# Sample attention: value pages awaited chunk by chunk, a quarter of them issued by another queue, first pages asked for one stage earlier

## The chip, the core and the metric

The program runs on one core of one Trainium2 chip. The metric is the device time of one execution in microseconds, taken as the median of several runs.

A core has TensorE (PE in the profile; its weight loads are PEld), VectorE (DVE), ScalarE (ACT), GpSimd (POOL) and SyncE (SP). SP, ACT and POOL can issue DMA transfers, each on a queue of its own. SP's queue is q1, ACT's is q10 and POOL's is q0.

## The reference

One decoder layer is computed for a prompt of 1024 tokens and for a decode group of 8 sequences with 8 new tokens each. The layer has three branches (an HGRN2 scan, an S5 scan, and sparse attention with compressed, selected and window parts), a gated merge and a SwiGLU block. The change touches only the sparse attention of the decode group. Its past is 4096 tokens, held in pages of 128 tokens that a page table names:

```python
past = {"kv": cache_nsa_kv[l, page_table].reshape(dec_b, n_past, 4, NSA_KV, HEAD_DIM), ...}
k_cmp = rms_norm(compress(full[:, :, 0], ...), qkn[1])
o_cmp, p_cmp = attend_dense(q, k_cmp, v_cmp, dist_c, dist_c >= 0, rel_bias)
idx = select_blocks(p_cmp.sum(axis=2), qpos, n_sel)
o_sel = sel_attend(q, qpos, idx, kb, vb, rel_bias)      # keys full[:, :, 2], values full[:, :, 3]
o_win, _ = attend_dense(q, buf[:, :, 0], buf[:, :, 1], dist_w, ..., rel_bias)
o_c = g[:, :, 0] * o_cmp + g[:, :, 1] * o_sel + g[:, :, 2] * o_win
```

The kernel computes the selected part over all 32 pages of a sequence with a mask on the blocks that were not selected, so every key page and every value page of all 8 sequences is read.

## The kernel before

The stages run one after the other: projections, HGRN, compress, sample attention, prompt attention, trunk. Each stage ends with a barrier of all engines, and its semaphores are cleared there.

**The end of the compress stage.** SP works through one list of its own: the window outputs (L1114 to L1116, which copy 4 MB from DRAM to DRAM), `load_queries` (eight transfers into `q_diag`, L1083, and two into `new_k`, L1085), then the first 8 key pages of the next stage (`sa.load_page`, L873), the first window (`sa.load_window`, L870), and the stores of `v_out` (L1126) and `kt_out` (L1128). It then waits for the two stores to land, and the stage ends. POOL's last work of the stage is to pair pages and to store rows.

**The sample attention stage.** It works through four pairs of sequences (`NP2` = 4, p = 0 to 3). For each pair there are 64 key pages and 64 value pages of 64 KB. The key pages of a pair come in 8 chunks (`NCK`), each with 4 pages of both sequences (h = 0, 1). They go into a ring of 32 pages, which is 4 chunks; a page's slot is free once TensorE has transposed it.

- TensorE does, for each chunk, 8 transposes (`turn_keys`, L1692) and 4 score matmuls (`key_scores`, L1717). After the 8 chunks of pair p it runs `selected(p - 1)`: it transposes the probabilities (L1765) and multiplies them with the value pages (L1784), in 8 chunks and a last one for the new tokens; each raises `os_part`. After pair 3 come `selected(2)` and `selected(3)`.
- SP issues three of every four key pages in groups of three, each group led by a read of three page numbers from the table in SBUF (`page_ids`, L803, a TENSOR_LOAD). A group waits until the ring slots are free (`turned`).
- ACT issues every fourth key page (`load_fourth`), and copies transposed keys and probabilities out of PSUM.
- POOL issues all value pages (L1569), in groups of four with one read of the table. Two buffers, for even and odd pairs, hold 64 pages each; from p = 2 on a chunk waits for `os_part` of pair p - 2.
- `selected(p)` waits for all 64 value pages of its pair at once (`v_in[p % 2]`).
- At the start ACT issues eight page loads and three small transfers and then takes the exponential of the gates; VectorE waits for it before its first scores. In every pair ACT takes `selected_exp(p)` ahead of `window_keys(p + 1)` and `keys(p + 1, 0)`.
- Behind its last key page SP loads the first tensors of the prompt stage.

Of the kernel before, what the change touches and what calls it, by code (L numbers as in the profile page):

```python
# [5 lines left out]
F32 = mybir.dt.float32  # L6
I32 = mybir.dt.int32
ACT = mybir.ActivationFunctionType
# [3 lines left out]
P = 128  # L12
# [844 lines left out]
class SampleFirst:  # L857
# [4 lines left out]
    def __init__(self, nc, new_sem):  # L862
        at = nc.alloc_sbuf_tensor_at
        self.k_pages = at("sa_k_pages", [P, self.RING, P], F32, offset=CompressFirst.PAGES)
        self.win = at("sa_win", [P, 2, 2, 4, 256], F32, offset=CompressFirst.PAIRED)
        self.k_in, self.win_in = [new_sem(f"sa_k_in{n}") for n in range(self.RING)], [new_sem("sa_win_in0"), new_sem("sa_win_in1")]
# [88 lines left out]
def compress_stage(nc, cache, page_table, tok, weights, cc, w2_in, qk_norm, mean_in, ident_in, rep_in, pick_in, rel_ext, onehot,  # L955
# [44 lines left out]
    with ExitStack() as ctx:  # L1000
# [49 lines left out]
        def _(sp):  # L1050
# [68 lines left out]
            for h in range(2):  # L1119
                ids = page_ids(nc, table, h * NPG, 4, ENG.SP, cache.shape[0])  # L1120
                for a in range(4):
                    sa.load_page(sp, cache, ids[a], 4 * h + a)
# [13 lines left out]
        def _(pool):  # L1136
# [13 lines left out]
            for b in range(SB + 1):  # L1150
# [9 lines left out]
                if b == 0:  # L1160
                    pool.memset(st.q_diag[:], 0.0).then_inc(pad_set, 1)

# [289 lines left out]
def sample_attention_stage(nc, cache, win_cache, qkv, overlap_in, st, sa, pa, pa_ins, last_sample, out_t):  # L1452
# [14 lines left out]
    with ExitStack() as ctx:  # L1467
# [6 lines left out]
        v_first = sb("v_pages0", [P, 2, NPG, P])  # L1474
# [4 lines left out]
        v_pages = (v_first, sb("v_pages1", [P, 2, NPG, P]))  # L1479
# [21 lines left out]
        k_in, win_in, v_in = sa.k_in, sa.win_in, [sem("v_in0"), sem("v_in1")]  # L1501
# [24 lines left out]
        def _(sp):  # L1526
            for p in range(NP2):
# [4 lines left out]
                for n in range(NCK):  # L1532
                    for h in range(2):
                        if p == 0 and n == 0:
                            continue
# [5 lines left out]
                        for a in range(3):  # L1541
                            sa.load_page(sp, cache, ids[a], 4 * m + a)
            heads_t, tok, copies, copies_w, kt_cmp, v_cmp = pa_ins
            sp.wait_ge(blk_mm, NP2)
# [16 lines left out]
        def _(pool):  # L1561
            for p in range(NP2):
                for n in range(NCK):
                    if p >= 2:
                        pool.wait_ge(os_part, (p - 2) * NT + n + 1)
                    for h in range(2):
                        ids = page_ids(nc, table, (2 * p + h) * NPG + 4 * n, 4, ENG.Pool, cache.shape[0])
                        for a in range(4):
                            pool.dma_start(v_pages[p % 2][:, h, 4 * n + a], cache[ids[a]][:, 384:512]).then_inc(v_in[p % 2], 16)  # L1569
# [5 lines left out]
        def _(act):  # L1575
# [7 lines left out]
            load_fourth(1)  # L1583
# [3 lines left out]
            for m in range(2, RING // 8):  # L1587
                load_fourth(m)
            act.wait_ge(gates_set, 1)
            act.activation(gates[:], gates[:], ACT.Exp, scale=-1.0).then_inc(gate_exp, 1)  # L1590
# [52 lines left out]
            for p in range(NP2):  # L1643
                c = cols[:, p % 2]
                act.wait_ge(cs_neg, p + 1)
# [10 lines left out]
                selected_exp(p)  # L1656
                if p + 1 < NP2:
                    window_keys(p + 1)
                    keys(p + 1, 0)
                if p >= 1:  # L1660
                    copy_out(p - 1)
# [6 lines left out]
        def _(pe):  # L1668
# [101 lines left out]
            def selected(p):  # L1770
# [3 lines left out]
                pe.wait_ge(v_in[p % 2], 2 * NPG * 16 * (p // 2 + 1))  # L1774
                pe.wait_ge(rep_copied, min(p + 2, NP2))
                for n in range(NT):
                    if n + 2 < NT:
                        turn_probs(p, n + 2)
                    pe.wait_ge(copied, nth[("prob", p, n)] + 1)
                    for a in range(4 if n < NT - 1 else 1):  # L1780
# [42 lines left out]
        def _(dve):  # L1823
# [7 lines left out]
            dve.wait_ge(gate_exp, 1)  # L1831
            dve.tensor_scalar(gates[:], gates[:], 1.0, None, ALU.add)
            dve.drain()
            dve.reciprocal(gates[:], gates[:])
# [16 lines left out]
            for p in range(NP2):  # L1851
# [19 lines left out]
                for n in range(NCK):  # L1871
# [7 lines left out]
                    if n == 0:  # L1879
# [5 lines left out]
                        dve.scalar_tensor_tensor(out=cmp_s[:], in0=cmp_s[:], scalar=TINY, in1=cmp_s[:], op0=ALU.is_ge, op1=ALU.mult).then_inc(cs_norm, 1)  # L1885
                    if n == 1:
# [1491 lines left out]
```

## Time and profile before

| | us |
|---|---|
| median of 3 runs | 2897.32 (2896.13 to 2905.93) |
| the profiled execution | 2891.28 |
| its span, first to last instruction | 2889.8 |
| compress stage ends, sample stage begins (TensorE's first work at) | 1259.17 |
| sample stage: TensorE's last instruction begins | 1462.31 |

Times in the rows are microseconds from the start of the span unless they say ns. A `q` behind an engine's name is its instruction sequencer, which issues the DMA transfers. A row of a timeline gives the start, the duration, the engine, the line, the operation, what it writes and reads, its shape, the number of merged instructions, and in brackets the idle time before it with what ended it.

### The profile page before, as it was taken

To read this page: it belongs to the slowest core of one execution; us is meant where nothing else is said; L and a number is where in the kernel's file an instruction comes from. 1 tells how busy PE (TensorE), PEld (TensorE's weight loads), DVE (VectorE), ACT (ScalarE), POOL (GpSimd) and SP (SyncE) were. 2 spreads that over 40 slices of the span, in tenths; PEclk is the share of its full clock that TensorE was granted. 3 is DMA by queue.
4 is the path that set the end of the run, shared out by engine and by line. 5 is a ranking of instruction groups with operands and counts; after the bars stand their busy time and mean duration, and the time that the engine had idled before them with its cause. 6 is when DMAs were issued, how large, how long until landed. Compare 5 with 4: busy or idle time off the path is not lost. (4 is left out here: it accounts for less than half of the span.)

```text
span 2889.8 us, 46533 instructions
## 1 busy us (share of the span) xinstructions
PE 2765.3 (96%) x17082; PEld 2545.3 (88%) x17082; DVE 1297.9 (45%) x3015; ACT 821.9 (28%) x1546; POOL 410.1 (14%) x554
## 2 busy tenths in 40 slices
PE   6999999999999899978889999999999999999999
PEld 5898899999998777754578888799999999999999
DVE  7555411443544676425546665545443321233321
ACT  4221111121121454434446665422321110111100
POOL 2111000222221443147700000000000000000000
PEclk8999999999999899989989999999999999999999
DMA  3222122231332788767811120433211123111122
GB/s 133 93 77 77 63 94 86 103 114 54 120 144 70 220 237 241 222 173 218 218 41 46 52 83 23 165 136 141 90 44 44 44 76 107 73 44 44 46 102 92
DMA packets 195302, 307.07 MB, mean 106 GB/s; under 512 B 42609, under 2 KB 148144, under 8 KB 192904
## 3 DMA queue, kind: packets, MB, share of 16 engines
q1 hardware_dynamic: 156804, 223.69, 24.4%
q0 software_dynamic: 19696, 60.97, 6.0%
q10 hardware_dynamic: 18644, 20.41, 2.3%
q8 instruction: 87, 1.43, 0.2%
q14 instruction: 71, 0.58, 0.1%
HBM read 239.72 MB, written 79.29 MB: 110 GB/s over the span
## 5 line engine op out<-in xcount | busy, mean ns | idle before, releaser
L2832 PE MATMUL tr_ps<-tr_act_in_r,tr_w_hi 128*128 128x364 f32 (+1 forms) x2496 | 485.1, 330 | 0.0
L2832 PEld LDWEIGHTS tr_ps<-tr_act_in_r,tr_w_hi 128*128 128x128 f32 x2496 | 426.8, 189 | 0.0
L2832 PE MATMUL tr_ps<-tr_wide_r,tr_w_hi 128*128 128x364 f32 (+1 forms) x1632 | 316.1, 329 | 0.0
L2832 PEld LDWEIGHTS tr_ps<-tr_wide_r,tr_w_hi 128*128 128x128 f32 x1632 | 277.5, 188 | 0.0
L2832 PE MATMUL tr_ps<-tr_act_in_r,tr_w_r 128*128 128x364 f32 (+1 forms) x1248 | 276.8, 330 | 0.0
L2832 PEld LDWEIGHTS tr_ps<-tr_act_in_r,tr_w_r 128*128 128x128 f32 x1248 | 218.1, 189 | 0.5 <-issue 0.5
L64 PE MATMUL hg_ps<-tokens_hi,gw_lo 128*128 128x364 f32 (+1 forms) x576 | 197.1, 342 | 8.7 <-ACT hg_g_stage L2415 5.1
L65 PE MATMUL hg_ps<-tokens_r,gw_hi 128*128 128x364 f32 (+1 forms) x576 | 192.7, 334 | 0.0
L66 PE MATMUL hg_ps<-tokens_hi,gw_hi 128*128 128x364 f32 (+1 forms) x576 | 192.3, 334 | 0.0
L2832 PE MATMUL tr_ps<-tr_wide_r,tr_w_r 128*128 128x364 f32 (+1 forms) x816 | 180.2, 329 | 0.0
L2932 ACT ACTIVATE tr_w_hi<-tr_w 128x1024 fp32r<-128x1024 f32 (+2 forms) x76 | 88.8, 1169 | 298.0 <-DMA tr_w<-w_down_in 184.7
L3033 DVE TENSOR_TENSOR tr_w_r<-tr_w,tr_w_hi 128x1024 fp32r<-128x1024 f32 (+2 forms) x76 | 103.7, 1364 | 145.8 <-ACT tr_w_hi L2932 145.3
L64 PE MATMUL np_ps<-wt_hi,tokens_r 128*128 128x388 f32 (+1 forms) x432 | 150.6, 349 | 15.8 <-DVE tokens_r L606 15.8
L1569 POOL DMA_DIRECT2D sa_v_pages<-cache_in x256 | 139.4, 545 | 90.9 <-issue 81.2
L65 PE MATMUL np_ps<-np_wt_r,tokens_hi 128*128 128x388 f32 (+1 forms) x432 | 147.5, 341 | 0.0
L66 PE MATMUL np_ps<-wt_hi,tokens_hi 128*128 128x388 f32 (+1 forms) x432 | 147.1, 341 | 0.0
L2832 PEld LDWEIGHTS tr_ps<-tr_wide_r,tr_w_r 128*128 128x128 f32 x816 | 141.4, 188 | 0.1
L1426 DVE TENSOR_TENSOR cc_raw_lo<-cc_ps,cc_raw_hi 128x256 fp32r<-128x256 f32 x264 | 98.1, 417 | 93.0 <-ACT cc_raw_hi L1235 92.8
L64 PE MATMUL cc_ps<-cc_raw_hi,cw_w_lo 128*128 128x512 f32 (+1 forms) x288 | 124.0, 431 | 3.8 <-DVE cc_raw_lo L1426 3.8
L1235 ACT ACTIVATE cc_raw_hi<-cc_ps 128x256 fp32r<-128x256 f32 x264 | 87.0, 386 | 130.4 <-PE cc_ps L1273 130.3
L64 PEld LDWEIGHTS hg_ps<-tokens_hi,gw_lo 128*128 128x128 f32 x576 | 111.3, 193 | 13.4 <-ACT hg_g_stage L2415 4.5
L2415 ACT ACTIVATE hg_g_stage<-hg_ps 128x364 f32<-128x364 f32 (+1 forms) x72 | 33.5, 471 | 283.0 <-PE hg_ps L66 283.0
(515 smaller groups left out, 5230.9 us busy)
## 6 DMA issues: line engine op xcount, KB each, us to landing
cc_pages<-cache_in SPq DMA_DIRECT2D x256, 128.0 KB, 3.3
tr_w<-w_gate_up_in SPq DMA_DIRECT2D x44, 512.0 KB, 3.3
sa_v_pages<-cache_in POOLq DMA_DIRECT2D x256, 64.0 KB, 2.7
proj_feat<-hg_g_stage POOLq DMA_DIRECT2D x24, 544.0 KB, 4.0
tr_act_in<-proj_feat SPq DMA_DIRECT2D x24, 544.0 KB, 5.4
sa_k_pages<-cache_in SPq DMA_DIRECT2D x194, 64.0 KB, 2.8
gw<-w_gates_in SPq DMA_DIRECT2D x24, 512.0 KB, 3.5
tr_w<-w_down_in SPq DMA_DIRECT2D x16, 704.0 KB, 4.0
```

The lines of the kernel that those rows point to most:

```text
L64: pe.matmul(out, w_lo, x_hi, start=first, stop=False)
L65: pe.matmul(out, w_hi, x_lo, start=False, stop=False)
L66: return pe.matmul(out, w_hi, x_hi, start=False, stop=last)
L1235: last = act.activation(raw_hi[:, i % 2, g, :, 32 * m:32 * m + 32].rearrange("p j (u c) -> p u j c", u=2), ps[:, at % 4, :].rearrange("p ( ...
L1426: last = dve.tensor_tensor(dst, ps[:, at % 4, :].rearrange("p (u g c j) -> p u g j c", u=2, g=2, c=16)[:, :, g], hi, ALU.subtract)
L1569: pool.dma_start(v_pages[p % 2][:, h, 4 * n + a], cache[ids[a]][:, 384:512]).then_inc(v_in[p % 2], 16)
L2415: act.activation(g_stage[:, s, a:z], ps[:, 5 + c, 0:z - a], ACT.Copy).then_inc(g_copied, 1)
L2832: last = pe.matmul(ps[:, 3 * bs + c, 0:z - a], wp, xp[:, a:z], start=(k == 0 and n == 0), stop=(k == len(tiles) - 1 and n == 2))
L2932: act.activation(w_hi[:, s, 0:n], w[:, s, 0:n], ACT.Copy).then_inc(w_hi_set, 1)
L3033: dve.tensor_tensor(w_lo[:, s, 0:n], w[:, s, 0:n], w_hi[:, s, 0:n], ALU.subtract).then_inc(w_split, 1)
```

## The change

The value pages are counted on one semaphore per buffer and chunk, and `selected` waits chunk by chunk. From p = 1 on POOL issues three of every four value pages, and SP issues the fourth, two for each chunk, behind the six key pages of that chunk; from p = 2 on SP waits for `os_part` of pair p - 2 before each. At the end of the compress stage SP asks for the first 32 key pages (was 8), in place, ahead of the window load and of the stores of `v_out` and `kt_out`; POOL, once the transposes of sample 7 are done, asks for the first 32 value pages (sequence 0), for which `v_first` gets a fixed address. In the sample stage SP then starts with chunk 4 and POOL with sequence 1. ACT's six early fourth pages go away. The exponential of the gates moves behind `keys(0, 0)`, VectorE finishes the gates in chunk 2 of pair 0, and in pair 0 ACT takes the window and first keys of pair 1 ahead of `selected_exp(0)`. SP waits for the last value pages before it loads the tensors of the prompt stage.

```diff
@@ class SampleFirst
+        self.v_first = at("sa_v_pages0", [P, 2, PAST // P, P], F32, offset=CompressFirst.PAIRED + 4 * 2 * 2 * 4 * 256)
+        self.v_in = [[new_sem(f"sa_v_in{x}_{n}") for n in range(PAST // BANK)] for x in range(2)]
@@ compress_stage, block.sync
             sp.wait_ge(paired_set, NU * SB + PU)
-            for h in range(2):
-                ids = page_ids(nc, table, h * NPG, 4, ENG.SP, cache.shape[0])
+            for m in range(sa.RING // 4):
+                ids = page_ids(nc, table, m % 2 * NPG + 4 * (m // 2), 4, ENG.SP, cache.shape[0])
                 for a in range(4):
-                    sa.load_page(sp, cache, ids[a], 4 * h + a)
+                    sa.load_page(sp, cache, ids[a], 4 * m + a)
             sp.wait_ge(tr, nth[("unit", NST - 1, groups[NST - 1] - 1)] + 1)
             sa.load_window(sp, win_cache, 0)
@@ compress_stage, block.gpsimd
+            pool.wait_ge(tr, nth[("unit", 2 * SB - 1, groups[2 * SB - 1] - 1)] + 1)
+            for n in range(NPG // 4):
+                ids = page_ids(nc, table, 4 * n, 4, ENG.Pool, cache.shape[0])
+                for a in range(4):
+                    pool.dma_start(sa.v_first[:, 0, 4 * n + a], cache[ids[a]][:, 384:512]).then_inc(sa.v_in[0][n], 16)
@@ sample_attention_stage, block.sync
                     for h in range(2):
-                        if p == 0 and n == 0:
+                        if p == 0 and n < RING // 8:
                             continue
...
+                    if p >= 1:
+                        for h in range(2):
+                            if p >= 2:
+                                sp.wait_ge(os_part, (p - 2) * NT + n + 1)
+                            page, = page_ids(nc, table, (2 * p + h) * NPG + 4 * n + 3, 1, ENG.SP, cache.shape[0])
+                            sp.dma_start(v_pages[p % 2][:, h, 4 * n + 3], cache[page][:, 384:512]).then_inc(v_fourth[p % 2][n], 16)
             heads_t, tok, copies, copies_w, kt_cmp, v_cmp = pa_ins
+            for n in range(NCK):
+                sp.wait_ge(v_in[1][n], 6 * 16 * (NP2 // 2))
+                sp.wait_ge(v_fourth[1][n], 2 * 16 * (NP2 // 2))
@@ block.gpsimd
-                    for h in range(2):
-                        ids = page_ids(nc, table, (2 * p + h) * NPG + 4 * n, 4, ENG.Pool, cache.shape[0])
-                        for a in range(4):
-                            pool.dma_start(v_pages[p % 2][:, h, 4 * n + a], cache[ids[a]][:, 384:512]).then_inc(v_in[p % 2], 16)
+                    for h in range(p == 0, 2):
+                        own = 4 if p == 0 else 3
+                        ids = page_ids(nc, table, (2 * p + h) * NPG + 4 * n, own, ENG.Pool, cache.shape[0])
+                        for a in range(own):
+                            pool.dma_start(v_pages[p % 2][:, h, 4 * n + a], cache[ids[a]][:, 384:512]).then_inc(v_in[p % 2][n], 16)
@@ block.scalar
-            load_fourth(1)
...
-            for m in range(2, RING // 8):
-                load_fourth(m)
-            act.wait_ge(gates_set, 1)
-            act.activation(gates[:], gates[:], ACT.Exp, scale=-1.0).then_inc(gate_exp, 1)
...
             for p in range(NP2):
                 c = cols[:, p % 2]
+                if p == 0:
+                    act.wait_ge(gates_set, 1)
+                    act.activation(gates[:], gates[:], ACT.Exp, scale=-1.0).then_inc(gate_exp, 1)
...
-                selected_exp(p)
+                    selected_exp(p)
                 if p + 1 < NP2:
                     window_keys(p + 1)
                     keys(p + 1, 0)
+                if p == 0:
+                    selected_exp(p)
@@ block.tensor, selected(p)
-                pe.wait_ge(v_in[p % 2], 2 * NPG * 16 * (p // 2 + 1))
...
                     pe.wait_ge(copied, nth[("prob", p, n)] + 1)
+                    if n < NCK:
+                        loads = p // 2 + 1
+                        pe.wait_ge(v_in[p % 2][n], 16 * (6 * loads + 2 * (p % 2 == 0)))
+                        if p >= 1:
+                            pe.wait_ge(v_fourth[p % 2][n], 32 * (p // 2 + p % 2))
```

VectorE's four gate instructions move from ahead of its first scores into chunk 2 of pair 0.

## Rows read from the trace of the kernel before

**Rows 1.** POOL's timeline in the sample stage, first two groups and the end.
```profile
1260.35 2.34 POOL L1569 DMA_DIRECT2D sa_v_pages<-cache_in  x4 [49.05 <-issue]
1263.09 2.31 POOL L1569 DMA_DIRECT2D sa_v_pages<-cache_in  x4 [0.41 <-issue]
...
1441.61 0.12 POOL L1572 MEMSET pa_kc_t<- 128x2 f32 x1
```

**Rows 2.** TensorE's waits in the sample stage: total us, times, longest.
```profile
PE sa_ps L1692 <- DMA sa_k_pages<-cache_in: 12.7, 18, 2.1
PE sa_ps L1710 <- ACT sa_win_kt L1601: 12.6, 2, 8.0
PE sa_ps L1765 <- DMA sa_v_pages<-cache_in: 9.2, 1, 9.2
```

**Rows 3.** TensorE's timeline, six places of the sample stage.
```profile
1260.90 1.91 PE L1692 MATMUL sa_ps<-st_ident,sa_k_pages 128*128 128x128 f32 x8
...
1334.13 0.44 PE L1692 MATMUL sa_ps<-st_ident,sa_k_pages 128*128 128x128 f32 x2 [0.95 <-DMA sa_k_pages<-cache_in]
...
1339.22 1.09 PE L1784 MATMUL sa_ps<-sa_v_pages,sa_probs_t 128*64 128x128 f32 x16
...
1420.38 1.08 PE L1717 MATMUL sa_ps<-sa_keys_t,st_q_diag 128*64 128x512 f32 x4
...
1446.58 1.11 PE L1765 MATMUL sa_ps<-st_ident,sa_scores 128*128 128x128 f32 x4 [9.23 <-DMA sa_v_pages<-cache_in]
...
1462.31 0.30 PE L1792 MATMUL sa_ps<-st_ident,sa_out_rows 128*64 128x128 f32 x1 [1.27 <-DVE sa_out_rows L1848]
```

**Rows 4.** SP's timeline: the end of the compress stage.
```profile
1202.44 41.92 SPq L1083 DMA_DIRECT2D st_q_diag<-heads_t  x8
...
1247.80 4.37 SPq L873 DMA_DIRECT2D sa_k_pages<-cache_in  x8
1252.22 0.98 SPq L870 DMA_DIRECT2D sa_win<-win_cache_in  x2
...
1253.75 0.36 SPq L1128 DMA_DIRECT2D cmp_kt<-cc_kp  x1
```

**Rows 5.** SP's waits from 1245 to 1470 us: total us, times, longest.
```profile
SPq L803 <- PE sa_ps L1692: 9.5, 12, 3.0
...
SPq L1000 <- DMA cmp_kt<-cc_kp: 3.7, 1, 3.7
SPq L803 <- PE sa_ps L1765: 1.7, 3, 0.7
SPq L803 <- PE sa_ps L1682: 1.2, 2, 0.6
```

**Rows 6.** SP's timeline in the sample stage, key pages of the first and last pair.
```profile
1260.18 31.60 SPq L873 DMA_DIRECT2D sa_k_pages<-cache_in  x42
...
1374.61 40.55 SPq L873 DMA_DIRECT2D sa_k_pages<-cache_in  x48
```

**Rows 7.** Table reads (L803) of SP, ACT and POOL: ns min/median/max.
```profile
L803 SPq TENSOR_LOAD <-st_table x62: 664/670/857, 1259.1 to 1412.9; - x62
...
L803 ACTq TENSOR_LOAD <-st_table x62: 271/277/563, 1259.1 to 1404.9; - x62
...
L803 POOLq TENSOR_LOAD <-st_table x64: 316/319/530, 1259.1 to 1437.3; - x64
...
L803 SPq TENSOR_LOAD <-st_table x1: 303/303/303, 1249.8 to 1249.8; - x1
```

**Rows 8.** ACT's timeline: one pair of single-page loads, each with its read.
```profile
1290.05 1.18 ACTq L873 DMA_DIRECT2D sa_k_pages<-cache_in  x2
```

**Rows 9.** DMA issues in the sample stage: count, KB each, median us to landing.
```profile
sa_k_pages<-cache_in SPq DMA_DIRECT2D x186, 64.0 KB, 2.8
```

**Rows 10.** Windows: busy us of PE, PEld, DVE, ACT, POOL; granted clock; DMA share, GB/s.
```profile
1225.00:1250.00 25.00, 24.54 (x173) 21.67 (x171) 7.96 (x14) 9.86 (x18) 0.00 (x0) 1.00 0.45 89
...
1270.00:1300.00 30.00, 24.78 (x129) 12.49 (x127) 10.90 (x32) 9.60 (x20) 23.50 (x45) 0.84 0.82 235
```

More of the change, by code:

```diff
@@ L1473, in sample_attention_stage @@
         sb("win_at", [P, 2, 2, 4, 256])
-        v_first = sb("v_pages0", [P, 2, NPG, P])
+        sb("v_pages0_at", [P, 2, NPG, P])
         keys_t = sb("keys_t", [P, 2, 2, BANK])
@@ L1478, in sample_attention_stage @@
         sb("k_pages_at", [P, (CompressFirst.PAGES - nc.sbuf_base) // 4 + RING * P])
-        v_pages = (v_first, sb("v_pages1", [P, 2, NPG, P]))
+        v_pages = (sa.v_first, sb("v_pages1", [P, 2, NPG, P]))
         scores = sb("scores", [R2, 2, KEYS])
@@ L1500, in sample_attention_stage @@
         gates_set, gate_exp = sem("gates_set"), sem("gate_exp")
-        k_in, win_in, v_in = sa.k_in, sa.win_in, [sem("v_in0"), sem("v_in1")]
+        k_in, win_in, v_in = sa.k_in, sa.win_in, sa.v_in
+        v_fourth = [[sem(f"v_fourth{x}_{n}") for n in range(NCK)] for x in range(2)]
         turned, copied = sem("turned"), sem("copied")
@@ L1830, in _ @@
             dve.tensor_scalar(cmp_bias[:, 0:CMP_FAR], cmp_bias[:, 0:CMP_FAR], near[:, 0:1], None, ALU.add)
[L1831 to L1834, printed above, removed]
             dve.drain()
@@ L1885, in _ @@
                         dve.scalar_tensor_tensor(out=cmp_s[:], in0=cmp_s[:], scalar=TINY, in1=cmp_s[:], op0=ALU.is_ge, op1=ALU.mult).then_inc(cs_norm, 1)
+                    if p == 0 and n == 2:
+                        dve.wait_ge(gate_exp, 1)
+                        dve.tensor_scalar(gates[:], gates[:], 1.0, None, ALU.add)
+                        dve.drain()
+                        dve.reciprocal(gates[:], gates[:])
+                        dve.drain()
                     if n == 1:
```

## The prediction

> **What bounds the kernel now.** I read POOL's and TensorE's timelines of the sample stage first, then TensorE's waits, then SP's timeline and waits, because the change moves work between queues in this stage and in the 60 us ahead of it. Everything outside it is left as it is. The page's chain of the last end was no help: it covers only the last stage.
>
> The stage lasts from 1259.1 to 1462.6, 203.5 us [rows 3]. POOL issues value pages with hardly a gap from 1260.35 to 1441.6: a group of four takes 2.74 us, and 64 groups fill 181 us [rows 1]. At the end `selected(3)` has to wait 9.2 us for its last page [rows 2], and TensorE goes on at 1446.58 [rows 3]. So POOL sets the end today.
>
> SP is nearly as full, and that is what the reader should see. Its key pages start at 1260.18 and end at 1374.61 + 40.55 = 1415.2 [rows 6], 156.1 us after the start of the stage. In that time it waits only 9.5 + 1.7 + 1.2 = 12.4 us for ring slots [rows 5]. What is left, 143.7 us, is issuing: 62 groups of three with a table read of 0.67 us each [rows 7] and three window loads of 0.98 us [rows 4], so a group costs (143.7 - 2.9) / 62 = 2.27 us. TensorE's 18 waits for key pages, 12.7 us [rows 2], show the other side: the keys come just in time or late.
>
> The end of the compress stage belongs to SP too. Its ten small loads hold it to 1247, then come 8 key pages in 4.37 us, the window, and at 1253.75 the `kt_out` store [rows 4]. SP then waits for that store to land [rows 5], and the barrier follows. Whatever SP issues between 1247 and 1253 moves the start of the next stage one for one.
>
> **The change, part by part.** I follow SP, since the sum below shows that it sets the end afterwards.
>
> *24 more key pages ahead of the barrier.* The 8 issues of today hold one inner table read of 0.30 us [rows 7], so an issue is (4.37 - 0.30) / 8 = 0.51 us [rows 4]. 24 issues and 6 reads are 12.3 + 1.8 = 14.1 us. Behind them on SP stand the window load and both stores, and behind those the barrier: nothing covers this, and the stage starts 14.1 us later. TensorE has nothing to do meanwhile.
>
> *32 value pages on POOL at about 1220 to 1243.* POOL is idle for the 49 us before 1260.35 [rows 1], so the issues are free. Their 2.1 MB use the same DMA engines as SP's backlog (eight transfers hold SP for 41.9 us [rows 4]). From below this costs nothing, as the DMA share from 1225 to 1250 is only 0.45; from above it is the whole transfer, 2.1 MB at the 235 GB/s of a busy stretch, 8.9 us [rows 10]. I take 2 us, near the lower end, because more than half the engines' time is free. The Trainium skill's page "DMA: Bandwidth & Descriptors", section on queues, rings and completion order, says that an engine takes turns between the queues that have work for it, a packet at a time; no row here shows the turns, and if SP's backlog gave up a full share, the upper bound would be the price.
>
> *SP's stream in the stage.* Eight groups remain in pair 0 and 48 in pairs 1 to 3: 56 x 2.27 = 127.1 us; windows 2.9 us. New are 48 single value pages, 46 of them ahead of the last key page. The trace has none on SP; ACT's are the nearest rows: a one-number read takes 0.28 us [rows 7], and two issues with a read between them 1.18 us [rows 8], so with the other read and some register work two cost 1.6 us, 0.8 each (0.28 + 0.51 = 0.79 gives the same). 46 x 0.8 = 36.8 us. From below it is the issue alone, 0.51 (13.3 us less); from above SP's own read of three numbers, 0.67 + 0.51 = 1.18 (17.5 us more). I take 0.8, since SP's read of four, 0.30 [rows 7], is as short as ACT's of one.
>
> The Trainium skill's same page, in its table of latencies and other measured facts, gives a register load from a tensor a floor of about 600 ns. The rows disagree for one number and for four and come near it for three; by the page a single would cost 0.32 us more and 46 of them 14.7 us.
>
> New waits: SP's first group now needs a ring slot from chunk 0, whose transposes end at 1262.81 [rows 3], 3.7 us after the start. At pairs 2 and 3 the first single waits for chunk 0 of `selected(p - 2)`, which TensorE reaches only behind the last keys of pair p - 1. From the last key group of a pair this takes landing 2.8 us [rows 9], the last transposes 1.0, and from their end to the end of value chunk 0 1340.31 - 1334.57 = 5.7 us [rows 3]: 9.5 us. SP has work for 1.6 + 0.98 + 4.5 = 7.1 us meanwhile, so it stands for 2.4 us, twice 4.8 us; queued behind are the next pair's key groups.
>
> The old 12.4 us of ring waits vanish, as SP is now always behind. The stream is 127.1 + 2.9 + 36.8 + 3.7 + 4.8 = 175.3 us instead of 156.1: **19.2 us longer**.
>
> *Behind the last key page.* Today 47.4 us follow to the end (1415.2 to 1462.6), 9.2 of them the wait for values. The last values now come early (POOL has 48 pages a pair, 33 to 40 us, in a pair that takes SP 50 us), so 38.2 us follow: **9.2 us back**.
>
> *ACT's and VectorE's reorder.* It removes the 4.6 and 8.0 us in which TensorE waits for `win_kt` [rows 2]. I cost it at nothing: TensorE reaches pair 1 sooner and waits there for SP. Without that cover it would be worth 12.6 us.
>
> *TensorE.* Two more waits per value chunk, and a lower clock where it idles: with waits the granted clock is 0.84 from 1270 to 1300 [rows 10]. Only what follows the last key page counts. I take 2 us, between 0 and 6.
>
> **Sum** 14.1 + 2 + 19.2 - 9.2 + 2 = **28.1 us slower**. Against the profiled execution, 2891.3, that is 2919.4. The median of the runs shown, 2897.3, lies 6.0 us above it, so I predict **2925 us**, 1.0% slower. (0.5% is 14.5 us, about what a measurement of this kernel can tell from no change.)
>
> **Rivals.** *The read on SP is dear.* If a single pays the long read of 0.67 us, the sum grows by 17.5 to 45.6 us: 2943. For it: all 62 reads of SP in the stage are that long; against it: those are of three numbers, and SP's of four was 0.30 [rows 7]. The skill's floor of 600 ns on the page named above would give nearly this. Chance 0.12.
>
> *SP's backlog gives way to the early value pages.* The term of 2 becomes 8.9: 2932. For it: SP is held by that backlog [rows 4]; against it: the share of 0.45 [rows 10]. Chance 0.10.
>
> *The moves pay for each other.* If a single costs only its issue, with the read hidden, the sum is 28.1 - 13.3 = 14.8; without the two terms of 2 it is 11: about 2908 to 2912, hardly to be told from no change. For it: only that the rows of singles come from ACT and not from SP. Chance 0.10.
>
> *Faster: TensorE sets the pace.* If SP kept ahead, TensorE would lose its waits for keys, `win_kt` and values, 12.7 + 12.6 + 9.2 = 34.5 us [rows 2], and 34.5 - 14.1 - 2 = 18 us would be won: 2879. It decides once SP's last key page comes about 9 us earlier in the stage than now, which takes a single of 0.8 - 28.1 / 46 = 0.19 us. An issue without a read is 0.51 [rows 4]. So the size of the removed waits speaks for it and the count of SP's issues against. Chance 0.08.
>
> The forecast itself holds the remaining 0.60. The cases above 0.5% slower are the forecast, the dear read and the backlog: 0.82; within: 0.10; faster: 0.08. The range leaves out the faster case at the bottom and the sum of dear read and backlog at the top: **2907 to 2946**.
>
> **What the profile of the changed kernel would show.** `kt_out` is issued at about 1270 and TensorE's sample stage starts at about 1275. SP's one-number reads take about 0.28 us; a chunk of pair 1 takes SP about 2 x 2.27 + 1.6 = 6.1 us. SP's waits on transposes fall to about 4 us, and two waits of some 2 us on value chunks appear. TensorE's wait for value pages is gone, and its waits for key pages are several times 12.7 us. POOL has gaps of many microseconds. The forecast is wrong if SP shows long idle waits in pairs 1 to 3, if the stage does not start late, or if the last key page is issued less than 10 us later after the start than now.

## The result and the profile after

The changed kernel takes 2938.15 us (median of 4 runs, 2937.57 to 2939.67) against 2897.34 us (4 runs, 2896.13 to 2905.93): a ratio of 1.0143, 95% interval 1.0123 to 1.0163. That is 40.8 us more in the medians, where 28 were forecast. The profiled executions differ by 46.3 us, 2937.57 against 2891.28.

A stage is counted here from TensorE's first instruction in it to its first in the next. In us:

| kernel | compress | sample | prompt | trunk |
|---|---|---|---|---|
| before | 304.2 | 205.9 | 340.2 | 1084.5 |
| after | 320.4 | 224.6 | 348.0 | 1085.3 |

The two stages that the change touches account for 16.2 + 18.7 = 34.9 us. Another 7.8 us lie in the prompt stage, whose code is the same. The remaining 3.6 us are 2.8 ahead of the compress stage and 0.8 in the trunk.

SP's timeline of after, from the end of the compress stage to the last key page; it answers to [rows 4, 6]:

```profile
1251.96 18.91 SPq L875 DMA_DIRECT2D sa_k_pages<-cache_in  x32
1270.93 0.97 SPq L872 DMA_DIRECT2D sa_win<-win_cache_in  x2
...
1272.44 0.36 SPq L1130 DMA_DIRECT2D cmp_kt<-cc_kp  x1
...
1340.61 3.67 SPq L875 DMA_DIRECT2D sa_k_pages<-cache_in  x6
1344.78 1.16 SPq L1556 DMA_DIRECT2D sa_v_pages<-cache_in  x2
1346.83 3.67 SPq L875 DMA_DIRECT2D sa_k_pages<-cache_in  x6
...
1457.95 4.37 SPq L875 DMA_DIRECT2D sa_k_pages<-cache_in  x6
```

The early key block holds SP for 18.97 us up to the window load, where it held it for 4.42. The `kt_out` store, which the barrier waits for, moves behind it to 1272.44. A chunk in which SP does not stand, its six key pages and two value pages, takes 1346.83 - 1340.61 = 6.22 us. The last key issue ends at 1457.95 + 4.37 = 1462.32.

SP's waits of after from 1245 to 1510 (total us, times, longest), answering to [rows 5]:

```profile
SPq L803 <- PE sa_ps L1710: 9.3, 12, 3.8
SPq L803 <- PE sa_ps L1806: 6.3, 4, 3.5
SPq L1002 <- DMA cmp_kt<-cc_kp: 3.7, 1, 3.7
```

The second row is new: SP waiting for a value chunk to be multiplied before it may overwrite it. The first is as large as its counterpart of before, 9.5 us, although the ring is now asked for later. A wait that is listed need not be time in which SP stood: in the trace SP's instructions stand apart only in the first of these twelve waits and in two of the four of the second row. The part on the prediction takes this up, for that is where the forecast went astray.

TensorE's waits of after from 1270 to 1505, answering to [rows 2]:

```profile
PE sa_ps L1700 <- PEq L99: 25.0, 1, 25.0
PE sa_ps L1710 <- DMA sa_k_pages<-cache_in: 21.9, 33, 2.5
...
PE sa_ps L1814 <- DVE sa_out_rows L1866: 2.5, 2, 1.3
```

The 25.0 us are the barrier. The wait for value pages at the end of the stage is gone, and so is the one for `win_kt`; that for key pages grew from 12.7 to 21.9 us. TensorE's timeline of after, the beginning and the end of the sample stage, answering to [rows 3]:

```profile
1278.16 1.94 PE L1700 MATMUL sa_ps<-st_ident,sa_win 128*128 128x128 f32 x8 [25.05 <-PEq L99]
...
1499.89 0.30 PE L1814 MATMUL sa_ps<-st_ident,sa_out_rows 128*64 128x128 f32 x1 [1.27 <-DVE sa_out_rows L1866]
...
1502.78 0.44 PE L2081 MATMUL pa_ps<-pa_ks_t_r,pa_q_s 128*128 128x128 f32 x1 [2.59 <-PEq L99]
```

POOL's timeline of after, answering to [rows 1]: the first early value group, and two later ones.

```profile
1224.56 2.33 POOL L1168 DMA_DIRECT2D sa_v_pages<-cache_in  x4 [10.55 <-issue]
...
1362.79 1.72 POOL L1587 DMA_DIRECT2D sa_v_pages<-cache_in  x3 [20.90 <-issue]
...
1418.20 1.72 POOL L1587 DMA_DIRECT2D sa_v_pages<-cache_in  x3 [14.49 <-issue]
```

POOL, which had hardly a gap before, now stands for 20.90 and 14.49 us at a time. It is no longer the engine that sets the end.

SP's and POOL's table reads of after (ns min/median/max): SP's for two singles, SP's for two groups of three, POOL's for its groups of three.

```profile
L803 SPq TENSOR_LOAD <-st_table x2: 279/279/279, 1344.3 to 1345.1; - x2
...
L803 SPq TENSOR_LOAD <-st_table x2: 672/673/674, 1339.8 to 1342.0; - x2
...
L803 POOLq TENSOR_LOAD <-st_table x47: 727/731/743, 1302.7 to 1456.7; - x47
```

A read of three numbers is the dear one, on POOL too: its reads of four took 319 ns in the median [rows 7], its new reads of three take 731.

### The profile page after: what moved, and what is told of

Read it like the earlier page. It is cut to its first block and busy times, and to the rows that moved or that the text cites. A ratio compares the mean times of both kernels' runs of the same rounds, so it can differ in the third digit from the quotient of the medians.

```text
span 2936.0 us, 46616 instructions
## 1 busy us (share of the span) xinstructions
PE 2803.7 (95%) x17082; PEld 2564.5 (87%) x17082; DVE 1298.7 (44%) x3015; ACT 823.8 (28%) x1546; POOL 382.5 (13%) x506
## 5 line engine op out<-in xcount | busy, mean ns | idle before, releaser
L65 PE MATMUL np_ps<-np_wt_r,tokens_hi 128*128 128x388 f32 (+1 forms) x432 | 147.7, 342 | 0.0
L64 PEld LDWEIGHTS hg_ps<-tokens_hi,gw_lo 128*128 128x128 f32 x576 | 111.3, 193 | 12.7 <-POOLq L94 3.9
L65 PEld LDWEIGHTS hg_ps<-tokens_r,gw_hi 128*128 128x128 f32 x576 | 111.2, 193 | 0.0
```

The source lines that it names most:

```text
L64: pe.matmul(out, w_lo, x_hi, start=first, stop=False)
L65: pe.matmul(out, w_hi, x_lo, start=False, stop=False)
```

## The experiments

All kernels below compute everything the reference asks for. Each was compared with runs of the kernel before on the same chip. Stage lengths in us; the time is a median where more than one run is named.

| run | compress | sample | last key page issued after stage start | prompt | time, ratio |
|---|---|---|---|---|---|
| before | 304.2 | 205.9 | 155.7 | 340.2 | 2891.28 profiled |
| after | 320.4 | 224.6 | 183.1 | 348.0 | 2938.15, 1.0143 |
| before_again | 302.4 | 204.7 | 153.1 | 347.1 | 2895.33 (1 run) |
| pool_alone | 319.7 | 190.6 | 140.8 | 343.6 | 2905.74 (10), 1.0028 [1.0002, 1.0053] |
| two_singles | 322.0 | 258.6 | 217.2 | 343.3 | 2966.73 (1) |
| keys_late | 304.9 | 233.7 | 196.2 | 340.2 | 2922.03 (1) |
| read_four | 321.6 | 204.3 | 164.2 | 350.5 | 2913.76 (1) |
| pool_keys_plain | 308.3 | 222.2 | 181.4 | 348.1 | 2922.41 (1) |
| values_early_read4 | 306.7 | 195.5 | 143.0 | 343.6 | 2890.58, 0.9978 [0.9961, 0.9996] |
| pool_keys | 307.4 | 188.0 | 147.7 | 354.3 | 2892.89 (7), 0.9972 [0.9943, 1.0002] |
| pool_keys_again | 305.5 | 187.3 | 145.2 | 346.9 | 2884.06 (11), 0.9962 [0.9946, 0.9978] |
| pool_keys_alone4 | 307.4 | 186.1 | 127.0 | 352.4 | 2879.56 (6), 0.9943 [0.9926, 0.9960] |
| wait_last | 307.5 | 169.8 | 127.3 | 358.7 | 2870.23 (6), 0.9915 [0.9890, 0.9939] |

**before_again**: the kernel before, unchanged, to see whether the 7.8 us of the prompt stage belong to the change.

> The kernel before once more, for a second trace of it. The first two traces give the prompt stage 340.2 us before and 348.0 us after the change, though no instruction of that stage was changed; in it TensorE's granted clock falls to half in 2 stretches before and in 5 after. If the longer prompt stage comes from the change (what SyncE loads late for it), this run shows 340 us again within 1 us, and so will every run of the kernel before. If it only depends on where the clock's falls happen to lie, the stage can come out anywhere between 340 and 350 us here, and its length goes with the number of half-clock stretches, about 4 us for each. The compress stage should take 304.2 and the sample stage 205.9 us, as in the first trace, within 2 us.

The prompt stage took 347.1 us here, with the code that took 340.2 in the first trace. Windows over the whole prompt stage of before, before_again and after (stretch; its length, busy us of PE, PEld, DVE, ACT, POOL; granted clock; DMA share, GB/s):

```profile
1465.11:1805.31 340.20, 321.48 (x2288) 292.26 (x2289) 210.99 (x1066) 204.48 (x609) 6.44 (x8) 0.94 0.15 49
```
```profile
1462.12:1809.24 347.12, 328.90 (x2288) 298.72 (x2289) 211.38 (x1066) 204.72 (x609) 6.44 (x8) 0.92 0.15 48
```
```profile
1502.78:1850.73 347.95, 329.76 (x2288) 299.35 (x2289) 211.77 (x1066) 204.55 (x609) 6.45 (x8) 0.92 0.15 48
```

VectorE and ScalarE are busy for the same time in all three; only TensorE's busy time grows, by 7 to 8 us, with a granted clock of 0.92 for 0.94, that is, with more of the stage spent at 1.2 GHz and not at 2.4. Added up over the stage, the time at 1.2 GHz is 37.5 us in three stretches in before (the expectation counts two), 54.4 us in four in before_again and 57.8 us in after. The kernel before alone thus spans nearly the whole 7.8 us, and they are not shown to be a price of the change. Measured against this trace the difference is 2937.57 - 2895.33 = 42.2 us: 18.0 in the compress stage, 19.9 in the sample stage, 0.9 in the prompt stage, and the rest around them, close to the 40.8 of the medians.

**pool_alone**: POOL issues all value pages again, SP none. Everything else of the change stays.

```diff
-                        own = 4 if p == 0 else 3
+                        own = 4
...
-                    if p >= 1:
-                        for h in range(2):
-                            if p >= 2:
-                                sp.wait_ge(os_part, (p - 2) * NT + n + 1)
-                            page, = page_ids(nc, table, (2 * p + h) * NPG + 4 * n + 3, 1, ENG.SP, cache.shape[0])
-                            sp.dma_start(v_pages[p % 2][:, h, 4 * n + 3], cache[page][:, 384:512]).then_inc(v_fourth[p % 2][n], 16)
```

> The changed kernel without SyncE's single value pages: GpSimd issues all of them, as before, and everything else stays. Theory (SyncE's stream sets the sample stage): 46 singles of 0.83 us (38 us) and the two stalls on value chunks (6 us) leave SyncE's stream, its last key page is issued about 140 us after the start instead of 184, 38 us follow, and the stage takes about 181 us instead of 224.6. The compress stage keeps its 320 us. In all 44 us less than the changed kernel, and some 9 us less than the kernel before (plus or minus 8 for the clock in the prompt stage). Rival (the value pages were the bound and stay it, since GpSimd again issues 192 of them in the stage behind its waits): the stage falls to no less than 203 us and the total stays above the kernel before. Rival (the 64 pages asked for early are what slows the change): the stage stays near 225 us.

The last key page came 140.8 us after the start of the stage, so the 46 singles ahead of it cost 183.1 - 140.8 = 42.3 us of SP's stream, their waits included. The run also weighs the key groups by themselves. Its stream holds 56 of them, the windows (2.9) and the first ring wait (3.7). With the last issue's 0.4 us, a group is (141.2 - 2.9 - 3.7) / 56 = 2.40 us on average, where the forecast has 2.27, by which the last page would have come at about 133. A group that nothing disturbs still takes 2.28 us in this trace, from one read to the next; 4.6 us of the stream are key page issues that last longer than their usual 0.333 us, and in two further waits SP stood for 1.1 us. The stage became shorter by 34.0 us, less than the 42.3, and ended at 190.6, not at the 181 expected. What took the place of the key pages was a wait at the end. TensorE's waits, then SP's, of this run:

```profile
PE sa_ps L1804 <- DVE sa_out_rows L1856: 11.5, 2, 10.2
```
```profile
SPq L1552 <- DMA sa_v_pages<-cache_in: 22.6, 3, 11.1
```

SP's new wait for the last value pages stands ahead of its loads for the prompt stage, and now it is long. VectorE prepares those prompt keys before it turns to `sa_out_rows`, and TensorE waits for VectorE. The last experiment takes this up.

**two_singles**: SP issues two of every four value pages, POOL the other two.

```diff
-                        own = 4 if p == 0 else 3
+                        own = 4 if p == 0 else 2
...
                         for h in range(2):
-                            if p >= 2:
-                                sp.wait_ge(os_part, (p - 2) * NT + n + 1)
-                            page, = page_ids(nc, table, (2 * p + h) * NPG + 4 * n + 3, 1, ENG.SP, cache.shape[0])
-                            sp.dma_start(v_pages[p % 2][:, h, 4 * n + 3], cache[page][:, 384:512]).then_inc(v_fourth[p % 2][n], 16)
+                            for a in (2, 3):
+                                if p >= 2:
+                                    sp.wait_ge(os_part, (p - 2) * NT + n + 1)
+                                page, = page_ids(nc, table, (2 * p + h) * NPG + 4 * n + a, 1, ENG.SP, cache.shape[0])
+                                sp.dma_start(v_pages[p % 2][:, h, 4 * n + a], cache[page][:, 384:512]).then_inc(v_fourth[p % 2][n], 16)
```

> The suspected cost doubled: SyncE issues two of every four value pages from pair 1 on, GpSimd the other two. Theory: 48 more singles of 0.83 us lengthen the sample stage by 38 to 40 us, to about 264 us; the compress stage stays at 320 us. Rival (the singles are hidden and the stage is long for another reason, late values or the clock): it stays within 5 us of 224.6, or gets shorter as GpSimd has less to do.

The stage grew by 34.0 us and the last key page moved by 34.1, though POOL had a third fewer pages to issue from pair 1 on. The end follows SP's count of issues, not POOL's. SP's timeline of this run, one chunk with four singles:

```profile
1342.77 3.67 SPq L875 DMA_DIRECT2D sa_k_pages<-cache_in  x6
1346.94 2.79 SPq L1557 DMA_DIRECT2D sa_v_pages<-cache_in  x4
1350.63 3.67 SPq L875 DMA_DIRECT2D sa_k_pages<-cache_in  x6
```

The chunk takes 7.86 us for 6.22, so one more single costs (7.86 - 6.22) / 2 = 0.82 us where SP does not stand. Of the 48 more, 46 stand ahead of the last key page, and its 34.1 us are 0.74 each. That is less than 0.82, since SP's two stops for value chunks in after, 3.5 and 2.2 us, are gone here.

**keys_late**: the 24 additional early key pages are taken out of the compress stage and issued first thing in the sample stage, in the same groups of four.

```diff
-            for m in range(sa.RING // 4):
+            for m in range(2):
...
-                        if p == 0 and n < RING // 8:
+                        if p == 0 and n == 0:
                             continue
...
-                        ids = page_ids(nc, table, (2 * p + h) * NPG + 4 * n, 3, ENG.SP, cache.shape[0])
-                        for a in range(3):
+                        own = 4 if p == 0 and n < RING // 8 else 3
+                        ids = page_ids(nc, table, (2 * p + h) * NPG + 4 * n, own, ENG.SP, cache.shape[0])
+                        for a in range(own):
```

> The part with the early key pages undone: SyncE asks for 8 key pages at the end of the compress stage, as before, and for the other 24 at the start of the sample stage, in groups of four. Theory (the 24 pages are on SyncE's path in either place): the compress stage gets 14.5 us shorter (about 306 us), the sample stage 14.6 us longer less the 3.8 us in which SyncE waits for its first ring slot (about 235 us), the sum 4 us less. Rival (they are only in the way ahead of the barrier, and the pages would be hidden in the sample stage): the compress stage is 14.5 us shorter and the sample stage stays at 225 us. Rival (asking early is a gain that the singles cover up): the sum is longer by several us.

The compress stage is back at 304.9, and the sample stage has grown by 9.1 to 233.7. SP's timeline of this run at the boundary:

```profile
1255.00 0.97 SPq L872 DMA_DIRECT2D sa_win<-win_cache_in  x2
...
1256.53 0.36 SPq L1130 DMA_DIRECT2D cmp_kt<-cc_kp  x1
1262.57 34.08 SPq L875 DMA_DIRECT2D sa_k_pages<-cache_in  x48
```

With the key block out of the way `kt_out` is issued 15.9 us earlier than in after (15.2 counted from the start of the compress stage), and the compress stage is 15.5 us shorter. The early value pages are still in this run, so their price for the compress stage is here the 0.7 to 2.5 us by which its 304.9 stands above the two traces of before (304.2 and 302.4). The work itself is only moved along SP's queue: compress and sample together are 538.6 us against 545.0, so in these two traces asking early cost 6.4 us more than asking late.

**read_four**: every read of three page numbers, on SP and on POOL, reads four and leaves the last unused.

```diff
-                        ids = page_ids(nc, table, (2 * p + h) * NPG + 4 * n, 3, ENG.SP, cache.shape[0])
+                        ids = page_ids(nc, table, (2 * p + h) * NPG + 4 * n, 4, ENG.SP, cache.shape[0])
...
-                        ids = page_ids(nc, table, (2 * p + h) * NPG + 4 * n, own, ENG.Pool, cache.shape[0])
+                        ids = page_ids(nc, table, (2 * p + h) * NPG + 4 * n, 4, ENG.Pool, cache.shape[0])
```

> The changed kernel with one size changed: wherever SyncE or GpSimd reads three page numbers for a group of three pages in the sample stage, it reads four and leaves the last unused. Theory (the stage is SyncE's stream of issues and reads): its reads of three take 0.67 us, of four 0.30 us, and 56 groups get 0.37 us shorter each: 20.7 us less in the sample stage, about 204 us instead of 224.6; compress stage 320 us. Rival (the reads are long in this stage whatever they read, or are hidden behind issues): the reads stay at 0.67 us, or the stage stays at 225 us.

The stage fell to 204.3, by 20.3 us. The table reads of this run in the sample stage, SP's and POOL's:

```profile
L803 SPq TENSOR_LOAD <-st_table x104: 271/297/476, 1274.9 to 1437.4; - x104
...
L803 POOLq TENSOR_LOAD <-st_table x56: 314/318/327, 1272.0 to 1429.8; - x56
```

56 reads on SP became 0.37 us shorter each, 20.7 us in all, and the stage gave back almost the whole of it. That SP's stream sets the end of the sample stage is shown from this side too, by a cut that leaves the count of transfers as it is.

**pool_keys_plain**: the 24 additional early key pages are issued by POOL, ahead of its early value pages, and counted on semaphores of their own, one for each group of four.

```diff
-            for m in range(sa.RING // 4):
+            for m in range(2):
...
+            pool.wait_ge(paired_set, NU * SB + PU)
+            for m in range(2, sa.RING // 4):
+                ids = page_ids(nc, table, m % 2 * NPG + 4 * (m // 2), 4, ENG.Pool, cache.shape[0])
+                for a in range(4):
+                    pool.dma_start(sa.k_pages[:, 4 * m + a], cache[ids[a]][:, 256:384]).then_inc(sa.k_early[m - 2], 16)
```

> The changed kernel with the 24 early key pages issued by GpSimd instead of SyncE, ahead of its early value pages, on semaphores of their own; SyncE again issues 8 at the end of the compress stage. The sample stage is as in the changed kernel. Theory (in the changed kernel these issues were slow only because SyncE's stores and the barrier stood behind them, and GpSimd is idle there): the compress stage takes 305 us instead of 320.4, the sample stage 224.6, 15 us less in all. Rival (the early transfers themselves delay SyncE's backlog, whoever issues them): the compress stage stays above 312 us.

The compress stage fell from 320.4 to 308.3, and the sample stage stayed near its 224.6, at 222.2. So most of the price in the compress stage was the queue that asks, not the asking: the same 24 transfers ahead of the same barrier cost 12.1 us less from an engine that has nothing else to do there. They are also asked for earlier, by POOL from 1214.05 on and by SP in after from 1251.96. Of the price 3.4 us more than in keys_late remain. They go with SP's eight query loads, which hold it for 47.2 us here and 44.7 there; that the early pages cause this is not shown by these two traces alone.

**values_early_read4**: of the change only the early value pages, the waits by chunk, SP's wait for the last value pages and the new order on ACT and VectorE stay. It is keys_late and pool_alone together, with SP's reads of four.

> Of the change only the waits by chunk, the 32 early value pages and the order of ACT and the gates are kept: no early key pages beyond 8, no value pages on SyncE; and SyncE reads four numbers for its groups. Theory: compress stage 305 us; SyncE's stream shrinks to about 127 us, so GpSimd's value pages set the end, the last of them issued at about 162 us after the start as in the run with GpSimd alone, and the stage takes 185 to 191 us, 15 to 20 us less than before the change. Rival (a kernel without SyncE's help stays bound by SyncE or TensorE): above 200 us.

195.5, some 5 us above the upper end of what was expected; TensorE's longest wait for `sa_out_rows` is 15.9 us here, the same wait as in pool_alone. The ratio of 0.9978 [0.9961, 0.9996] is just below one: with SP's added issues away, the rest of the change, helped by the shorter reads, no longer costs anything.

**pool_keys** and **pool_keys_again**: early key pages on POOL, reads of four, and SP keeps one value page of eight. The second run is the same kernel, executed more often.

```diff
-                        for h in range(2):
-                            if p >= 2:
...
+                        if p >= 2:
+                            sp.wait_ge(os_part, (p - 2) * NT + n + 1)
+                        page, = page_ids(nc, table, (2 * p + 1) * NPG + 4 * n + 3, 1, ENG.SP, cache.shape[0])
+                        sp.dma_start(v_pages[p % 2][:, 1, 4 * n + 3], cache[page][:, 384:512]).then_inc(v_fourth[p % 2][n], 16)
```

> A version drawn from the theory: the 24 early key pages on GpSimd ahead of the early value pages, reads of four numbers, and SyncE takes one value page of every eight (24 instead of 48), GpSimd the rest. Theory: compress stage 305 us; SyncE's last key page at 134 to 140 us, GpSimd's last value page at 145 to 152 us, sample stage about 176 us against 205 before the change; in all 25 to 30 us faster than the kernel before, with 8 us of play from the clock in the prompt stage. Rival (TensorE or the transfers set a floor near 190 us): the sample stage stays at 190 us or more.

> The version with one value page of eight on SyncE once more, in more rounds. Theory: compress and sample stage together 495 us, within 3 us, as in its first trace, against 507 to 510 in the two traces of the kernel before, so 12 to 15 us faster but for the prompt stage, which came out between 340 and 354 us in kernels that do not differ in it. Rival (the gain is taken back by the prompt stage because of what is loaded for it late): the prompt stage is again near 354 us.

188.0 and 187.3 us, not the 176 expected and near the figure of a floor, but not by a floor: the prompt stage begins 40.3 and 42.2 us behind SP's last key page, as it did in after (41.5). SP's list still set the end, and it was longer than I had reckoned; its last key page came at 147.7 and 145.2. The prompt stage took 354.3 us in the first trace and 346.9 in the second, so the same kernel varies there by 7.4 us.

**pool_keys_alone4**: as pool_keys, but SP issues no value page at all.

> The version with early key pages on GpSimd and reads of four, but with no value pages on SyncE at all. Theory: compress stage 307 us; SyncE's last key page at 125 to 140 us; GpSimd's last value page at about 162 us, so the values set the end again and the sample stage takes 188 to 191 us, as in the run where GpSimd issued all value pages, against 188.0 where SyncE took one in eight. In all 10 to 16 us faster than the kernel before. Rival (SyncE's 24 singles and their stalls were what held that version at 188): clearly below 185 us.

SP's last key page came 18 to 21 us earlier than in the two runs above, and the stage became only 1 to 2 us shorter. Here there is a floor, and the rows name it: TensorE's and SP's waits, and VectorE's and SP's timelines.

```profile
PE sa_ps L1813 <- DVE sa_out_rows L1865: 22.4, 2, 21.2
```
```profile
SPq L1558 <- DMA sa_v_pages<-cache_in: 32.9, 3, 21.4
```
```profile
1433.87 1.23 DVE L1953 CAST pa_kw_hi<-pa_kw_t 128x2048 fp32r<-128x2048 f32 x1 [20.10 <-DMA pa_kw_t<-heads_t]
```
```profile
1425.91 1.25 SPq L920 DMA_DIRECT2D pa_kw_t<-heads_t  x2
```

Read from the bottom: SP issues the load of `pa_kw_t` only at 1425.91, after standing 32.9 us in its wait for the last value pages. VectorE is idle for 20.10 us until that load lands and casts it at 1433.87. The rows of `sa_out_rows` come behind that cast on VectorE, and TensorE waits 21.2 us for them. The stage came out 2 us below what was expected, but the cause is not the expected one, POOL's value pages: TensorE has multiplied the last of them by 1427.4, more than 21 us before its next work.

**wait_last**: the kernel above with SP's wait for the value pages behind the loads of the prompt stage that do not need it.

```diff
-            for n in range(NCK):
-                sp.wait_ge(v_in[1][n], 8 * 16 * (NP2 // 2))
...
                 sp.dma_start(pa.v_all[:, n], qkv[0:TP, c:c + P].rearrange("(n p) c -> p n c", p=P)).then_inc(pa.values_in, 16)
+            for n in range(NCK):
+                sp.wait_ge(v_in[1][n], 8 * 16 * (NP2 // 2))
```

> The version without value pages on SyncE, with one line moved: SyncE's new wait for the last value pages stands behind the loads of the prompt stage's tensors instead of ahead of them (those loads write other places than the value pages that are waited for). In the version before it SyncE sat 21.4 us in that wait, VectorE 20 us for the keys that it then loaded, and TensorE 21.2 us for VectorE's last rows. Theory: this chain goes, and the sample stage takes 165 to 170 us instead of 186.1, with the compress stage at 307 us; in all 1.0 to 1.3% faster than the kernel before. Rival (GpSimd's last value page at 158 us sets the end in any case, as thought so far): the stage stays above 180 us.

169.8 us, 16.3 less for one wait moved. TensorE's waits in the stage and its last steps, then POOL's last value group:

```profile
PE sa_ps L1711 <- DMA sa_k_pages<-cache_in: 5.0, 11, 1.0
PE sa_ps L1813 <- DVE sa_out_rows L1865: 2.5, 2, 1.3
```
```profile
1425.13 1.09 PE L1805 MATMUL sa_ps<-sa_v_pages,sa_probs_t 128*64 128x128 f32 x16 [0.51 <-DMA sa_v_pages<-cache_in]
...
1430.64 0.45 PE L2080 MATMUL pa_ps<-pa_ks_t_r,pa_q_s 128*128 128x128 f32 x1 [2.48 <-PEq L99]
```
```profile
1417.35 2.31 POOL L1585 DMA_DIRECT2D sa_v_pages<-cache_in  x4 [0.22 <-issue]
```

POOL issues the last value group at 1417, and TensorE waits 0.51 us for it at 1425: both come to their end nearly together. POOL's last value page is issued 158.8 us after the start of the stage here and in pool_keys_alone4, so it was not what held that kernel at 186.1. At 0.9915 [0.9890, 0.9939], 2870.23 us against 2893.18 on the same chip, this version beats both kernels. It keeps of the change the early pages (all but 8 keys on POOL), the waits by chunk and the new order on ACT. It also has the reads of four, which are no part of the change; what they alone would give the kernel before was not tried.

## Why the prediction was right, and which term was too small

**Bound.** The forecast said that SP's list of issues would set the end in place of POOL's. That is shown by three runs that change SP's list alone or nearly so: two_singles +34.0 us in the stage for +34.1 at the last key page, read_four -20.3 for 20.7 us of reads, and pool_alone -34.0. POOL had less to do in the first and more in the last, so its list does not explain them.

**Compress stage.** Forecast 14.1 for the issues and 2 for the contention, 16.1 in all. The key block grew by 18.97 - 4.42 = 14.55 us, and the stage by 16.2 (18.0 against before_again). keys_late and values_early_read4 have the early value pages and no early key pages beyond 8; they stand 0.7 to 4.3 us above the two traces of before, and the 2 us lie between. In all runs with the early value pages SP's eight query loads hold it for 43.9 to 47.2 us, against 41.9 and 40.6 in the two of before. Both terms stand.

**Singles.** Forecast 1.6 us for two; an unstalled chunk took 6.22 for the forecast 6.14, and a read of one number 0.279 us for 0.28. A single that nothing disturbs takes 0.84 us in the trace of after. The dear read falls with that. The Trainium skill's page "DMA: Bandwidth & Descriptors", section "Latency and other measured facts", states a floor of about 600 ns for such a load; the reads of one number (279 ns) and of four (297 ns) are below it.

**Waits.** The first ring wait is listed at 3.8 us (forecast 3.7), but SP's read begins 2.8 us after the start of the stage. The waits for value chunks are listed at 6.3 us; SP stood in them for 5.7 (forecast 4.8).

**The term that was too small** is SP's stream, and the step that failed is the sentence "the old 12.4 us of ring waits vanish". The stream was forecast to grow by 19.2 us; it ended 1462.32 - 1278.16 = 184.2 us after the start of the stage for 156.1 before, 28.1 more. The 12.4 us had been taken off SP's time of before as idle time. But of the 17 reads with a listed wait 16 begin about 0.05 us after SP's last instruction and last 0.67 us, as the reads without one do. Only once in the stage did SP stand longer than half a microsecond, for 2.6 us. The other 9.8 us were part of what the stream cost. 7.0 of them are key page issues that last longer than the usual 0.333 us; why some do was not tried. SP's key page issues of before in the sample stage (ns min/median/max):

```profile
L873 SPq DMA_DIRECT2D sa_k_pages<-cache_in x186: 332/333/1374, 1260.2 to 1414.8; - x186
```

With 2.6 us taken off for 12.4, a group of before is (156.1 - 2.9 - 2.6) / 62 = 2.43 us on average. The 2.27 of the forecast is near the 2.28 of a group that nothing disturbs, so the price of the single issue was right, partly by luck; what had no term was the disturbance. Added up from the trace of after, in us:

| part of SP's stream | forecast | measured |
|---|---|---|
| wait for the first ring slot | 3.7 | 2.8 |
| 56 key groups | 127.1 | 132.5 |
| 46 singles | 36.8 | 40.1 |
| windows | 2.9 | 3.1 |
| stops for value chunks | 4.8 | 5.7 |
| together | 175.3 | 184.2 |

The groups are 2.37 us each and the singles 0.87 for 2.28 and 0.84 undisturbed. Issues beyond 0.333 us make up 3.0 us of the key pages and 1.3 of the value pages, and a few short stops of about 0.3 us most of the rest. What was to vanish was never there to be won, and the sign that the forecast itself had named says so: SP's listed waits on transposes were to fall to about 4 us and stayed at 9.3.

**Behind the last key page.** Forecast 38.2 us; measured 1500.19 - 1462.32 = 37.9. The 9.2 us for the value wait came back, and the 2 us set aside for TensorE's clock were not needed. TensorE's waits for key pages grew less than "several times", from 12.7 to 21.9.

**The sum.** In the two stages 28.1 us were forecast and 34.9 measured: 8.9 more on SP, less the 2 us that were not needed. The rest of the 40.8 lies, by the two traces, in stages whose code did not change, and the kernel before varies there as well. That 2938 lies inside the range owes something to luck: its upper part was put there for the dear read, which did not come.

**The other rivals.** That SP's backlog gives way fully to the early value pages (8.9 us) is excluded by keys_late and values_early_read4, with 4.3 us at most. "The moves pay for each other" would need singles without a price for their read; two_singles shows 0.82 us. "Faster: TensorE sets the pace" needed SP ahead, and in after SP's last key page came 27.4 us later in the stage. The rival's mechanism is real all the same: with POOL asking for the early keys, shorter reads and the wait moved, SP's last key page comes at 127.3 us, TensorE waits 5.0 us for keys, and the kernel is faster than before.

**Open.** What sets how much of the prompt stage runs at 1.2 GHz. Its length went from 340.2 to 358.7 us over these runs with the same instructions, and by 7 us between two traces of one kernel, twice. It goes with the time at that level: 37.5 us of it in before (340.2), 53.3 in pool_keys_again (346.9), 74.4 in pool_keys (354.3) and 85.6 in wait_last (358.7). The longest, 358.7, belongs to the fastest kernel, wait_last, with a granted clock of 0.88 there; whether its faster sample stage brings that on, or it fell so in that one trace, was not tried. No run changes the new order on ACT and VectorE alone either; that it costs nothing is argued from TensorE's waits, where the one for `win_kt` is gone.

## What to carry to other kernels

Before you move an issue to an earlier point, list what stands behind it on that engine's queue. Here 24 page requests stood ahead of the store that ends the stage, and asking early moved the barrier by as much as the asking took; an idle engine asked for the same pages for 12 us less. Balance engines that issue by price times count, with the price measured over the whole stream: take a listed wait off only where the instruction really lasts longer or a gap stands before it. And when a stream becomes faster, look again at every wait that stands ahead of the next stage's loads: the one for the value pages was harmless in the changed kernel and worth 16.3 us two steps later.

## What the runs showed of the hardware

A table read of three numbers takes 0.67 us on SP and 0.73 on POOL. A read of four takes 0.30 and 0.32, and one of a single number 0.28 on SP. Reading one number that is thrown away made the sample stage 20.3 us shorter. And with the same instructions, and VectorE and ScalarE busy for the same time, the prompt stage took 340.2 us at a mean granted clock of 0.94 and 347.1 at 0.92. Over the 13 traces its length follows the time that TensorE's clock stood at 1.2 GHz, from 36.9 us with 340.2 to 85.6 with 358.7.
